# Recurrence of a hybrid decoder step: the norm, the gate, the sample outputs and the row pitch rearranged

## The chip, the cores and the metric

One Trainium2 chip, one of its cores. The metric is the device time of one launch in microseconds; less is better. TensorE is called PE, VectorE DVE, ScalarE ACT, GpSimd POOL, SyncE SP.

## What is computed

A decoder trunk of two layers for 512 prompt tokens and 8 sample tokens (520 columns), model width 1024. Each layer is half-step SwiGLU FFN (width 2816), token mixer, half-step FFN, each with RMSNorm and shift, scale and gate from a conditioning vector. Layer 0 mixes by a gated linear recurrence of 8 heads (state 128 x 128), layer 1 by latent attention. The part that the change touches:

```python
def gla_tokens(q, k, v, logg, S0):          # the 8 sample tokens, one step each
    def step(S, inp):
        qt, kt, vt, gt = inp
        S = jnp.exp(gt)[..., None] * S + kt[..., :, None] * vt[..., None, :]
        return S, jnp.einsum('bhk,bhkv->bhv', qt, S)

def hgrn_layer(h, mix, a, lb, w_in, g_out, w_out):
    q, f, i, g = jnp.split(h @ w_in, 4, axis=-1)
    log_forget = jnp.logaddexp(jnp.log(lb), jnp.log1p(-lb) + jax.nn.log_sigmoid(ff))
    k = (1.0 - lb) * jax.nn.sigmoid(-ff)
    o, S = mix(a, heads(jax.nn.silu(q)), heads(k), heads(i), heads(log_forget))
    o = rmsnorm(o, g_out.reshape(HG_HEADS, HG_DV)).reshape(Bn, T, -1)
    return (o * jax.nn.silu(g)) @ w_out, S

x = x + 0.5 * mods[:, 0, 2] * swiglu(mod(x, 0), w_ffn_gu[l, 0], w_ffn_down[l, 0])
h = mod(x, 1)
y, S = hgrn_layer(h, ...)
x = x + mods[:, 1, 2] * y
x = x + 0.5 * mods[:, 2, 2] * swiglu(mod(x, 2), w_ffn_gu[l, 1], w_ffn_down[l, 1])
```

## The kernel before

Activations lie with features on the 128 partitions and the 520 tokens along the row; a width of 1024 is 8 chunks (k). Every large product is made in three passes from high and low halves (`passes`, L715 to L717): high weight by high activation, high by low, low by high. A tile is one k step of one output chunk: two column halves (260, and 260 or 262 with two columns that carry the shift) by three passes, 6 matmuls. The normed activations are `hn_hi`/`hn_lo` (layer 0 and its FFNs, and part of the hidden values of each second FFN half) and `hnb_hi`/`hnb_lo` (layer 1), rows of `NX` = 522 words, one row a k step; hidden values are `hid_hi`/`hid_lo`, rows of 520 words.

Weights come in slots of 128 x 2048 words: SP queues the DMA into `raw` (4 buffers in turn), ACT rounds it to `w_hi` (`split_hi`, L1459), DVE makes `w_lo` = raw - w_hi (`split_lo`, L1904), PE waits for that in `split`. Between weight slots lie slots of the modulation matrices (`ada`, L746): four matmuls of 256 columns side by side, each in 32 columns of the array; after four such slots ACT copies the result to `rows`, PE transposes it (`ada_comb`, L760, event "comb") and DVE adds it to the modulation table (`add_mods`).

The recurrence is one head after another. Each engine's program goes through the same list of events (`hgrn_events`, for the last head `last_events`; `project_events` for the first projection); the order in that list is the order of the instructions on every engine, written by hand. While head h recurs, the tiles of head h+1's projection ("tiles", 32 per head: c = 0 query, 1 forget, 2 value, 3 gate; in the last head 32 tiles of the output projection, "first_out") stand between its steps, as cover. The events of a head: "vt" transposes v; eight "level" products, after each of which DVE multiplies queries and keys and masks into `attn` (L2225 to L2247); the next level waits for `level_ready`; "finish" 0, 1, 3 end the next head's query, forget and key, and gate; "outer" makes k v for four samples (ACT copies to `kvo`, DVE updates the sample states `ss`, L2271); "outs" gives the sample outputs (L1055); "kt" transposes k; "state" multiplies, DVE makes the chunk states `st` (L2254, L2256); "out" gives the head's output (L1047, L1049; the fifth matmul waits for `st`). The head's RMSNorm: "square" on ACT, "stat" sums on PE, ACT takes the root, "invert" is DVE's reciprocal (L2204), "scale" multiplies by it (L2207, L2208), "gain" by gain and gate (L2211), "halves" splits to `o_hi`/`o_lo` (L1929, L1930). Psum banks 4 and 5 alternate for these products (`att`): ACT or DVE must have read a bank before it is used again.

After the last head, `second_out` makes the rest of the output projection: 8 chunks (c) of tiles k = 4 to 7; chunk c needs the residual of chunk c - 2 in x (`x_upd`), which DVE adds (`residual`, L2036 to L2041), and then ACT and DVE prepare the next stage's `hn`.

Of the kernel before, what the change touches and what calls it, by code (L numbers as in the profile page):

```python
# [32 lines left out]
NX = NT + 2  # L33
HIDDEN = (slice(0, HT), slice(HT, NT))
# [94 lines left out]
def hgrn_events(slab, normed=True, scaled=True):  # L129
# [5 lines left out]
    norm = lambda kind: g(kind) if normed else []  # L135
    scale = lambda kind: g(kind, 2) if scaled else []
    comb = g("comb") if slab == ADA_S - 2 else []
    return (g("vt") + t(0, 3) + g("level", 0) + scale("scale") + t(3, 3) + g("level", 1) + scale("gain") + t(6, 3)
            + g("level", 2) + scale("halves") + g("finish", 0)
            + t(9, 3) + g("level", 3) + t(12, 2) + g("outer", 0) + t(14, 2) + ada(0) + g("level", 4) + g("finish", 1)  # L140
            + norm("square") + t(16, 2) + g("level", 5) + t(18, 2) + g("outer", 1) + t(20, 2) + g("level", 6) + norm("stat") + t(22, 2)
            + g("level", 7) + t(24, 2) + g("outs", normed) + g("kt") + t(26, 2) + g("state")
            + t(28, 2) + norm("invert") + g("out") + t(30, 2) + ada(1) + comb + g("finish", 3) + g("end"))


def last_events():

    t = lambda a, n: [("first_out", a, n)]
    g = lambda kind, j=0: [(kind, j, 0)]
    norm = lambda j: g("scale", j) + g("gain", j) + g("halves", j)  # L150
    return (g("vt") + t(0, 2) + g("level", 0) + g("scale", 2) + t(2, 2) + g("level", 1) + g("gain", 2) + t(4, 2) + g("level", 2)
            + g("halves", 2) + t(6, 2)
            + g("level", 3) + t(8, 2) + g("outer", 0) + t(10, 2) + g("level", 4) + g("square", 1) + t(12, 2) + g("level", 5)
            + t(14, 2) + g("ada", 2) + g("outer", 1) + t(16, 2) + g("level", 6) + g("stat") + t(18, 2) + g("level", 7)
            + g("outs", True) + t(20, 2) + g("kt") + t(22, 2) + g("state") + g("invert") + g("out") + norm(1)
            + t(24, 2) + g("end") + g("square", 2) + t(26, 2) + g("stat") + g("stats") + g("invert") + norm(0) + t(28, 4)
            + g("ada", 3) + g("comb"))


def project_events():  # L160
    return [("fresh", 0, 16), ("finish", 0, 0), ("ada", 0, 0), ("ada", 1, 0), ("finish", 1, 0), ("tiles", 16, 16),
            ("ada", 2, 0), ("ada", 3, 0), ("comb", 0, 0), ("finish", 3, 0)]


def build(nc, a, y_prompt, y_sample, st_prompt, st_sample, ckv_prompt, kr_prompt, ckv_sample, kr_sample):
    ctx = ExitStack()
    with ctx:
# [23 lines left out]
        def sem(name):  # L191
# [5 lines left out]
        hn_hi = place("hn_hi", [P, KD, NX], F32R)  # L197
        hn_lo = place("hn_lo", [P, KD, NX], F32R)
# [63 lines left out]
            ar, ("hnb_hi", [P, KD, NX], F32R), ("hnb_lo", [P, KD, NX], F32R), ("hx_hi", [P, MFA - KD, NT], F32R),  # L262
# [4 lines left out]
        after_hnb = ar + (2 * 4 * KD * NX + 63) // 64 * 64  # L267
# [427 lines left out]
        def _(pe):  # L695
# [242 lines left out]
            def hgrn_step(events, q, first):  # L938
# [8 lines left out]
                for kind, j, n in events:  # L947
# [86 lines left out]
                    elif kind == "state":  # L1034
                        out, done = att()
                        other = T.n["att"] % 2
                        pe.wait_ge(att_read[other], T.at(f"att{other}", 1))
# [13 lines left out]
                    elif kind == "outs":  # L1051
                        out, done = att()
                        pe.wait_ge(ss_done, T.at("head", 3, 2))
                        for b in range(NS):
                            mm = pe.matmul(out[:, b:b + 1], ss[:, q, b, :], qs[:, q, NP + b:NP + b + 1],  # L1055
                                           start=True, stop=True)
                        if j:
                            mm = pe.matmul(out[:, NS:2 * NS], ones[:], s1[:, NP:NT], start=True, stop=True)
# [34 lines left out]
            hgrn_step(hgrn_events(0, False, False), 0, False)  # L1093
            hgrn_step(hgrn_events(2, True, False), 1, False)
            hgrn_step(hgrn_events(0), 0, False)
            per = {"slot": 8, "lo": 4, "ada": 1, "comb": 1, "proj": 2, "att": 32, "att0": 16, "att1": 16, "level": 16,
                   "head": 2, "ns": 2}
            with T.loop(pe, 2, per):
                for q in (1, 0):
                    hgrn_step(hgrn_events(2 * q), q, False)  # L1100
# [342 lines left out]
        def _(act):  # L1443
# [18 lines left out]
            def ada(slab):  # L1462
                split_hi()
# [91 lines left out]
            def second_out(xh):  # L1555
                for c in range(KD):
                    if c % 4 == 0:
                        split_hi()
                        T.add("slot")
                    x_square(c, updated(c))  # L1560
                    scaled(c, xh)
                T.add("res", KD)

            def hgrn_step(events, q, h):
# [6 lines left out]
                for kind, j, n in events:  # L1571
                    if kind in ("tiles", "fresh"):
                        if j in (0, LATE) or n == 16:
                            split_hi()
                        for c in range(4):
                            if not j < 8 * (c + 1) <= j + n:
                                continue
                            if c == 0:
                                if kind == "fresh":
                                    x_root_of()  # L1580
                                act.wait_ge(q_read, T.at("proj", 1))
# [12 lines left out]
                    elif kind == "finish" and j == 3:  # L1594
# [3 lines left out]
                        hn = 0 if h is None else h + 1  # L1598
                        act.activation(sgx.unsqueeze(1), gg[:, bass.ds(hn, 1), :], ACT.Sigmoid, bias=bcol[:, 4:5]
                                       ).then_inc(act_part, 1)  # L1600
                        T.add("proj")
                    elif kind == "first_out":
                        if j in (0, 24):
# [5 lines left out]
                    elif kind == "ada":  # L1609
                        ada(j)  # L1610
# [1027 lines left out]
```

## Time and profile before

| what | us |
|---|---|
| median of 3 runs | 2469.06 (2468.73 to 2470.11) |
| the profiled execution, its own time | 2469.06 |
| its span in the profile | 2467.5 |
| PE busy | 2368.5 (96%) |
| DVE busy | 1220.7 (49%) |
| ACT busy | 672.3 (27%) |
| the recurrence (first head's transposes to the end of the output projection) | about 491 to 868 |

Busy time of PE is that of overlapping matmuls, so a stream is read by how many of them a stretch holds, and a gap by PE's list of waits. PEld is the weight load of PE. "PEclk", the first number after the engines in a row of stretches, is the share of 2.4 GHz that was granted on average; at 0.5 it is 1.2 GHz. Times are from the start of the span.

### The profile page before, as it was taken

Reading aid. Unit: us, or ns where it says so; the run is one execution under the profiler, and the core shown is the slowest. Engines: PE = TensorE matmul, PEld = TensorE weight load, DVE = VectorE, ACT = ScalarE, POOL = GpSimd, SP = SyncE. Lnnn points to the kernel's source line nnn. Section 1 sums busy time; section 2 is a strip of 40 time slices with the busy share of each in tenths; the row PEclk is TensorE's granted clock in tenths of the full one; section 3 lists DMA queues with packets and bytes.
Section 4 is the critical chain, followed back from the end, with each engine's and each line's share of the span. In section 5 each row is a group of like instructions: output and inputs, shape, how many; then the busy total and the mean of one; then the engine's idle time right before and its main releaser. Section 6 shows DMA issues by size and latency. Waiting matters only on the chain.

```text
span 2467.5 us, 45676 instructions
## 1 busy us (share of the span) xinstructions
PE 2368.5 (96%) x19640; PEld 2241.6 (91%) x19640; DVE 1220.7 (49%) x2261; ACT 672.3 (27%) x833; POOL 50.5 (2%) x75
## 2 busy tenths in 40 slices
PE   6999999999999899999999999999888989999999
PEld 4999999899998799999999999999666679999998
DVE  4443345466767754434465443445554426443443
ACT  3222122223333322212243221213433323211213
POOL 1000000000000000000000000000000100000000
PEclk8999999999999999999999999999899979999999
DMA  7553352443433344434334533222213513223322
GB/s 260 184 169 112 128 171 86 140 148 111 133 113 125 104 138 154 144 106 159 122 94 140 176 132 107 86 71 76 75 40 118 221 41 92 87 73 106 95 66 72
DMA packets 315302, 294.54 MB, mean 119 GB/s; under 512 B 15550, under 2 KB 286101, under 8 KB 314130
## 3 DMA queue, kind: packets, MB, share of 16 engines
q1 hardware_dynamic: 308880, 260.41, 32.6%
q0 software_dynamic: 6112, 31.75, 3.4%
q8 instruction: 114, 1.87, 0.3%
q14 instruction: 34, 0.28, 0.0%
q10 hardware_dynamic: 162, 0.23, 0.0%
HBM read 284.83 MB, written 7.51 MB: 118 GB/s over the span
## 4 chain that ended last, share of the span: by engine, by line
PE 87%; DVE 8%; ACT 2%; issue 1%; DMA 1%; SPq 0%; DVEq 0%; ACTq 0%
PE ps L715 25%; PE ps L717 24%; PE ps L716 24%; PE ps L746 3%; PE ps L1019 2%; DVE w_lo L1904 1%; PE ps L1342 1%; PE ps L1321 1%; PE ps L1268 1%; PE ps L1363 1%; PE ps L1269 1%; PE ps L1289 1%; ACT w_hi L1459 1%; PE ps L1025 1%; PE ps L1055 1%
## 5 line engine op out<-in xcount | busy, mean ns | idle before, releaser
L715 PE MATMUL ps<-hn_hi,w_hi 128*128 128x260 f32 (+1 forms) x2608 | 761.1, 292 | 10.3 <-DVE w_lo L1904 4.7
L717 PE MATMUL ps<-hn_hi,w_lo 128*128 128x260 f32 (+1 forms) x2608 | 743.0, 285 | 0.0
L716 PE MATMUL ps<-hn_lo,w_hi 128*128 128x260 f32 (+1 forms) x2608 | 742.9, 285 | 0.0
L1904 DVE TENSOR_TENSOR w_lo<-raw,w_hi 128x2048 fp32r<-128x2048 f32 (+5 forms) x201 | 381.3, 1899 | 334.0 <-ACT w_hi L1459 331.7
L715 PEld LDWEIGHTS ps<-hn_hi,w_hi 128*128 128x128 f32 x2608 | 495.4, 190 | 30.0 <-issue 19.8
L716 PEld LDWEIGHTS ps<-hn_lo,w_hi 128*128 128x128 f32 x2608 | 497.0, 191 | 1.6 <-issue 1.4
L717 PEld LDWEIGHTS ps<-hn_hi,w_lo 128*128 128x128 f32 x2608 | 495.1, 190 | 0.0
L1459 ACT ACTIVATE w_hi<-raw 128x2048 fp32r<-128x2048 f32 (+4 forms) x193 | 318.9, 1654 | 584.7 <-DMA raw<-in_w_ffn_gu 384.0
L715 PE MATMUL ps<-hnb_hi,w_hi 128*128 128x260 f32 (+1 forms) x1456 | 416.2, 286 | 2.2 <-DVE zr L2354 1.8
L717 PE MATMUL ps<-hnb_hi,w_lo 128*128 128x260 f32 (+1 forms) x1456 | 415.5, 285 | 0.0
L716 PE MATMUL ps<-hnb_lo,w_hi 128*128 128x260 f32 (+1 forms) x1456 | 413.3, 284 | 0.0
L715 PEld LDWEIGHTS ps<-hnb_hi,w_hi 128*128 128x128 f32 x1456 | 276.1, 190 | 5.8 <-issue 2.9
L716 PEld LDWEIGHTS ps<-hnb_lo,w_hi 128*128 128x128 f32 x1456 | 276.0, 190 | 0.1
L717 PEld LDWEIGHTS ps<-hnb_hi,w_lo 128*128 128x128 f32 x1456 | 275.6, 189 | 0.0
L1999 DVE COPY bcol<-ps 128x1 f32<-128x1 f32 x214 | 32.8, 153 | 381.6 <-PE ps L717 381.4
L715 PE MATMUL ps<-hid_hi,w_hi 128*128 128x260 f32 x704 | 199.1, 283 | 0.0
L716 PE MATMUL ps<-hid_lo,w_hi 128*128 128x260 f32 x704 | 198.8, 282 | 0.0
L717 PE MATMUL ps<-hid_hi,w_lo 128*128 128x260 f32 x704 | 198.7, 282 | 0.0
L1516 ACT ACTIVATE sg<-sg,bcol 128x520 f32<-128x520 f32 x88 | 64.3, 731 | 486.7 <-DVE sg L2012 486.7
L715 PEld LDWEIGHTS ps<-hid_hi,w_hi 128*128 128x128 f32 x704 | 132.3, 188 | 0.8 <-issue 0.8
L717 PEld LDWEIGHTS ps<-hid_hi,w_lo 128*128 128x128 f32 x704 | 132.5, 188 | 0.0
L716 PEld LDWEIGHTS ps<-hid_lo,w_hi 128*128 128x128 f32 x704 | 132.5, 188 | 0.0
(368 smaller groups left out, 2762.8 us busy)
## 6 DMA issues: line engine op xcount, KB each, us to landing
raw<-in_w_ffn_gu SPq DMA_DIRECT2D x176, 512.0 KB
raw<-in_w_ada SPq DMA_DIRECT2D x144, 512.0 KB
raw<-in_w_ffn_down SPq DMA_DIRECT2D x96, 384.0 KB
raw<-in_hg_w_in SPq DMA_DIRECT2D x32, 512.0 KB
raw<-in_w_ffn_down SPq DMA_DIRECT2D x32, 256.0 KB
raw<-in_kv_w_ada SPq DMA_DIRECT2D x16, 512.0 KB
ss<-in_state_hgrn POOLq DMA_DIRECT2D x8, 512.0 KB, 9.2
out<-ss POOLq DMA_DIRECT2D x8, 512.0 KB, 3.6
```

What stands on the lines that cost most here:

```text
L715: pe.matmul(out, wh, xh[:, half], start=start, stop=False)
L716: pe.matmul(out, wh, xl[:, half], start=False, stop=False)
L717: return pe.matmul(out, wl, xh[:, half], start=False, stop=stop)
L746: mm = pe.matmul(ps[g * GW:(g + 1) * GW, 6, 0:ADA_W], scz[:, k, :], w[:, kk, g * ADA_W:(g + 1) * ADA_W], start=(k == 0), stop=(k == KD - 1 ...
L1019: mm = pe.matmul(later(out[:, s], j), kk[:, q, s], later(qs[:, q, s], j), start=True, stop=True)
L1025: mm = pe.matmul(out[:, b * P:(b + 1) * P], v, ident, start=True, stop=True)
L1055: mm = pe.matmul(out[:, b:b + 1], ss[:, q, b, :], qs[:, q, NP + b:NP + b + 1], start=True, stop=True)
L1268: pe.matmul(ps[:, 4 + b, 0:n], qn[:, s, t * P:(t + 1) * P], kn[:, s, 0:n], start=True, stop=False)
L1459: act.activation(w_hi[:, r, 0:n], raw[r][:, 0:n], ACT.Copy).then_inc(hi_done, 1)
L1516: act.activation(sg[:, b, :], sg[:, b, :], ACT.Silu, bias=bcol[:, b:b + 1]).then_inc(silu_done, 1)
L1904: ins = dve.tensor_tensor(w_lo[r][:, c], raw[r][:, c], w_hi[:, r, c], ALU.subtract)
L1999: return dve.tensor_copy(bcol[:, n:n + 1], ps[:, 2 * m + 1, HT:HT + 1])
```

## The change

Four parts. **Rows:** `hn` and `hnb` rows are 524 words instead of 522 (`ROW`). **Order of a head:** the reciprocal of the norm stands behind the last level, scale behind the sample outputs, gain and halves behind the head's output; the gate ("finish" 3) stands behind level 0 of the following head, as do the modulation transposes ("comb") ahead of it; the loop has three rounds of two heads instead of two. **Sample outputs:** the queries are the stationary operand (32 columns of `qs`, the last 8 of them the samples) and the states of two samples the moving one, four matmuls in four column groups; the outputs lie on a diagonal, so ACT copies 256 columns to `kvo`, PE transposes them (event "turn") and ACT picks every 33rd or 34th column. **Last turn and output projection:** the same order, the modulation transposes go behind six tiles of `second_out`, and the splits of the last weight slots between its chunks. In the first projection the second slot's split is made behind the root of the norm.

```diff
+ROW = NX + 2
...
-            + norm("square") + t(16, 2) + g("level", 5) + t(18, 2) + g("outer", 1) + t(20, 2) + g("level", 6) + norm("stat") + t(22, 2)
-            + g("level", 7) + t(24, 2) + g("outs", normed) + g("kt") + t(26, 2) + g("state")
-            + t(28, 2) + norm("invert") + g("out") + t(30, 2) + ada(1) + comb + g("finish", 3) + g("end"))
+    return (g("vt") + t(0, 3) + comb + g("level", 0) + g("finish", 3) + t(3, 3) + g("level", 1) + t(6, 3) + g("level", 2)
+            + g("finish", 0) + t(9, 3) + g("level", 3) + t(12, 2) + g("outer", 0) + t(14, 2) + ada(0) + g("level", 4)
+            + g("finish", 1) + norm("square") + t(16, 2) + g("level", 5) + t(18, 2) + g("outer", 1) + t(20, 2) + g("level", 6)
+            + norm("stat") + t(22, 2) + g("level", 7) + norm("invert") + t(24, 2) + g("kt") + g("outs", normed)
+            + norm("scale") + t(26, 2) + g("turn") + g("state") + t(28, 2) + g("out") + norm("gain") + norm("halves")
+            + t(30, 2) + ada(1) + g("end"))
...
-            + g("outs", True) + t(20, 2) + g("kt") + t(22, 2) + g("state") + g("invert") + g("out") + norm(1)
-            + t(24, 2) + g("end") + g("square", 2) + t(26, 2) + g("stat") + g("stats") + g("invert") + norm(0) + t(28, 4)
-            + g("ada", 3) + g("comb"))
+            + g("invert", 1) + t(20, 2) + g("kt") + g("outs", True) + g("scale", 1) + t(22, 2) + g("turn") + g("state")
+            + g("ahead") + g("out") + g("gain", 1) + g("halves", 1) + g("end") + g("square", 0, 1) + t(24, 2) + g("stat")
+            + g("stats") + t(26, 2) + g("invert") + t(28, 4) + g("scale") + g("gain") + g("halves") + g("ada", 3, 2))
...
-        hn_hi = place("hn_hi", [P, KD, NX], F32R)
-        hn_lo = place("hn_lo", [P, KD, NX], F32R)
+        hn_hi = place("hn_hi", [P, KD, ROW], F32R)
+        hn_lo = place("hn_lo", [P, KD, ROW], F32R)
...
+                pe.wait_ge(head_hi, H - 1)
                 for c in range(2):
                     for k in range(4, 7):
                         out_tile(c, k, 4)
+                ada_comb()
                 pe.wait_ge(head_hi, H)
...
-                        for b in range(NS):
-                            mm = pe.matmul(out[:, b:b + 1], ss[:, q, b, :], qs[:, q, NP + b:NP + b + 1],
-                                           start=True, stop=True)
+                        for g in range(CG):
+                            mm = pe.matmul(out[g * GW:(g + 1) * GW, 0:2 * P], qs[:, q, NT - GW:NT],
+                                           ss[:, q, 2 * g:2 * g + 2, :].rearrange("p b v -> p (b v)"), start=True, stop=True,
+                                           tile_position=(0, g * GW))
...
+                    elif kind == "turn":
+                        out, done = att()
+                        other = T.n["att"] % 2
+                        pe.wait_ge(att_read[other], T.at(f"att{other}", 1))
+                        for e in range(2):
+                            mm = pe.transpose(out[:, e * P:(e + 1) * P], kvo[:, e, :], ident)
...
                                 if kind == "fresh":
                                     x_root_of()
+                                    split_hi()
...
                                 if kind == "fresh":
                                     norm(hn_hi, hn_lo)
+                                    split_lo()
...
                 for c in range(KD):
-                    if c % 4 == 0:
+                    out_chunk(c)
+                    if c == 1:
+                        add_mods(col)
+                    if c in (1, 4, 6):
                         split_lo()
-                    out_chunk(c)
```

DVE, the end of the last head's turn: level 7 masked into `attn`, a residual chunk (`x`), the states (`st`), the norm of head 6 (`sgs` holds root and reciprocal, `s_118` the scaled head, `o_hi`/`o_lo` its halves). Before:

```order
L2247 COPY_PREDICATED attn<-lmask,ps 128x4x64
L2036 TENSOR_TENSOR t_77<-ps,gate 128x8
L2039 SCALAR_TENSOR_TENSOR x<-ps,gate,x 128x260
L2039 SCALAR_TENSOR_TENSOR x<-ps,gate,x 128x252
L2041 TENSOR_TENSOR x<-x,t_77 128x8
L2254 COPY st<-ps 128x128
L2256 SCALAR_TENSOR_TENSOR st<-st,tot,ps 128x128 x3
L2204 RECIPROCAL sgs<-sgs 128x512
L2207 RECIPROCAL sgs<-sgs 128x8
L2208 TENSOR_TENSOR s_118<-og,sgs 128x520
L2211 SCALAR_TENSOR_TENSOR s_118<-s_118,vec,gg 128x520
L1929 CAST o_hi<-s_118 128x520
```

Now:

```order
L2266 COPY_PREDICATED attn<-lmask,ps 128x4x64
L2223 RECIPROCAL sgs<-sgs 128x512
L2226 RECIPROCAL sgs<-sgs 128x8
L2227 TENSOR_TENSOR s_118<-og,sgs 128x520
L2049 TENSOR_TENSOR t_77<-ps,gate 128x8
L2052 SCALAR_TENSOR_TENSOR x<-ps,gate,x 128x260
L2052 SCALAR_TENSOR_TENSOR x<-ps,gate,x 128x252
L2054 TENSOR_TENSOR x<-x,t_77 128x8
L2273 COPY st<-ps 128x128
L2275 SCALAR_TENSOR_TENSOR st<-st,tot,ps 128x128 x3
L2230 SCALAR_TENSOR_TENSOR s_118<-s_118,vec,gg 128x520
```

Both reciprocals and the scale (L2226, L2227 now) have moved ahead of the chunk and the states; the same move, without the chunk, is made in every head of the loop, where the low halves of a weight slot (`w_lo`) follow the states before and now.

ACT, the first projection: root of the norm, sigmoids of query and forget, high halves of the second weight slot (`w_hi<-raw_53`). Before:

```order
L1498 ACTIVATE root_72<-ps,eps 128x8
L1500 ACTIVATE root<-ps,eps 128x520
L1582 ACT_TABLE_LOAD
L1582 ACTIVATE sgs<-qs,bcol 128x520
L1585 ACTIVATE sgs<-s_118,bcol 128x520
L1586 ACTIVATE s_118<-s_118,bcol 128x520
L1459 ACTIVATE w_hi<-raw_53 128x2048
```

Now:

```order
L1503 ACTIVATE root_72<-ps,eps 128x8
L1505 ACTIVATE root<-ps,eps 128x520
L1463 ACTIVATE w_hi<-raw_53 128x2048
L1588 ACT_TABLE_LOAD
L1588 ACTIVATE sgs<-qs,bcol 128x520
L1591 ACTIVATE sgs<-s_118,bcol 128x520
L1592 ACTIVATE s_118<-s_118,bcol 128x520
```

The high halves have moved ahead of the table load and the three sigmoids.

PE, a middle head: sample outputs (`ss` by `qs`), sum of squares of the samples (`s_118`), transposes of k. Before:

```order
L716 MATMUL ps<-hn_lo,w_hi 128x262
L717 MATMUL ps<-hn_hi,w_lo_58 128x262
L1055 MATMUL ps<-qs,ss 128x1 x8
L1058 MATMUL ps<-s_118,ones 128x8
L1032 MATMUL ps<-cst,kk 128x128 x4
L715 MATMUL ps<-hn_hi,w_hi 128x260
L716 MATMUL ps<-hn_lo,w_hi 128x260
```

Now:

```order
L1028 REGISTER_ALU
L942 REGISTER_ALU
L1032 MATMUL ps<-cst,kk 128x128 x4
L1051 REGISTER_ALU
L1053 MATMUL ps<-ss,qs 32x256 x4
L1057 MATMUL ps<-s_118,ones 128x8
L713 MATMUL ps<-hn_hi,w_hi 128x260
```

Eight matmuls of one column have become four of 256 columns on 32 partitions of output, behind the transposes of k.

## Rows read from the trace of the kernel before

**Rows 1.** busy us, share and instructions of each engine, whole span (part 1 of the page)

```profile
PE 2368.5 (96%) x19640; PEld 2241.6 (91%) x19640; DVE 1220.7 (49%) x2261; ACT 672.3 (27%) x833; POOL 50.5 (2%) x75
```

**Rows 2.** costliest groups (part 5 of the page): busy, mean ns; idle before

```profile
L715 PE MATMUL ps<-hn_hi,w_hi 128*128 128x260 f32 (+1 forms) x2608 | 761.1, 292 | 10.3 <-DVE w_lo L1904 4.7
...
L715 PE MATMUL ps<-hnb_hi,w_hi 128*128 128x260 f32 (+1 forms) x1456 | 416.2, 286 | 2.2 <-DVE zr L2354 1.8
```

**Rows 3.** stretches: us, then busy us of PE, PEld, DVE, ACT, POOL; clock, DMA

```profile
657.40:700.00 42.60, 42.36 (x366) 40.18 (x365) 30.44 (x67) 15.35 (x24) 2.35 (x3) 1.00 0.40 128
...
784.60:838.00 53.40, 45.16 (x353) 40.92 (x352) 40.16 (x92) 16.43 (x25) 2.02 (x3) 0.94 0.28 98
838.00:873.00 35.00, 30.41 (x233) 29.67 (x233) 27.24 (x63) 13.76 (x18) 0.00 (x0) 0.95 0.36 118
```

**Rows 4.** PE's waits from 784 to 870: us in total, times, longest

```profile
PE ps L715 <- DVE x L2041: 4.6, 3, 2.6
...
PE ps L1047 <- DVE st L2256: 1.5, 1, 1.5
...
PE ps L1019 <- DVE attn L2247: 0.3, 1, 0.3
```

**Rows 5.** PE's waits from 440 to 488

```profile
PE ps L715 <- DVE w_lo L1904: 4.7, 1, 4.7
```

**Rows 6.** PE's waits from 488 to 860

```profile
PE ps L1019 <- DVE qs L2243: 3.1, 5, 1.5
PE ps L760 <- ACT rows L1468: 2.8, 5, 0.7
```

**Rows 7.** stretches of streams: hid (down projection), then hnb (gate and up)

```profile
200.00:269.00 69.00, 69.00 (x577) 69.00 (x574) 23.96 (x40) 13.16 (x9) 0.00 (x0) 1.00 0.36 115
...
2075.00:2209.00 134.00, 134.00 (x1102) 134.00 (x1103) 64.73 (x92) 29.26 (x25) 0.00 (x0) 1.00 0.27 81
```

**Rows 8.** timeline of PE, one chunk on hnb, first matmul of successive k steps

```profile
2100.57 0.28 PE L715 MATMUL ps<-hnb_hi,w_hi 128*128 128x260 f32 x1
...
2101.31 0.28 PE L715 MATMUL ps<-hnb_hi,w_hi 128*128 128x260 f32 x1
...
2102.02 0.28 PE L715 MATMUL ps<-hnb_hi,w_hi 128*128 128x260 f32 x1
```

**Rows 9.** chain of work from 680 to 700: start, us, what

```profile
688.17 1.68 PE ps L1055 x16
...
690.07 0.49 PE ps L1032 x4
```

**Rows 10.** timeline of PE: start, us, engine, line, op, count

```profile
697.23 0.28 PE L717 MATMUL ps<-hn_hi,w_lo 128*128 128x262 f32 x1
697.44 1.07 PE L746 MATMUL ps<-raw,scz 128*32 128x256 f32 x16
698.45 0.66 PE L1011 MATMUL ps<-cst,vv 128*128 128x128 f32 x4
```

**Rows 11.** timeline of ACT and DVE at the first projection

```profile
460.45 0.69 ACT L1500 ACTIVATE root<-ps,eps 128x520 f32<-128x520 f32 x1 [0.61 <-PE ps L782]
...
470.00 1.89 ACT L1459 ACTIVATE w_hi<-raw 128x2048 fp32r<-128x2048 f32 x1
...
471.93 2.29 DVE L1904 TENSOR_TENSOR w_lo<-raw,w_hi 128x2048 fp32r<-128x2048 f32 x1 [2.55 <-ACT w_hi L1459]
```

**Rows 12.** stretches around the first projection

```profile
459.00:463.00 4.00, 4.00 (x30) 3.83 (x29) 2.88 (x7) 2.25 (x3) 0.00 (x0) 1.00 0.04 12
...
474.00:480.00 6.00, 5.72 (x28) 5.72 (x29) 1.08 (x3) 0.00 (x0) 0.00 (x0) 0.55 0.69 216
```

**Rows 13.** timeline of DVE in one head's turn

```profile
662.89 0.70 DVE L2208 TENSOR_TENSOR s<-og,sgs 128x520 f32<-128x520 f32 x1
...
687.57 0.44 DVE L2247 COPY_PREDICATED attn<-lmask,ps 128x256 f32<-128x256 uint32 x1
...
696.83 3.34 DVE L2204 RECIPROCAL sgs<-sgs 128x512 f32<-128x512 f32 x1
```

More of the change, by code:

```diff
@@ L134, in hgrn_events @@
     ada = lambda j: g("ada", slab + j)
[L135 to L140, printed above, removed]
-            + norm("square") + t(16, 2) + g("level", 5) + t(18, 2) + g("outer", 1) + t(20, 2) + g("level", 6) + norm("stat") + t(22, 2)
-            + g("level", 7) + t(24, 2) + g("outs", normed) + g("kt") + t(26, 2) + g("state")
-            + t(28, 2) + norm("invert") + g("out") + t(30, 2) + ada(1) + comb + g("finish", 3) + g("end"))
+    norm = lambda kind: g(kind, 1) if normed else []
@@ L146, in last_events @@
 def last_events():
     t = lambda a, n: [("first_out", a, n)]
[L149 to L154, printed above, removed]
-            + g("outs", True) + t(20, 2) + g("kt") + t(22, 2) + g("state") + g("invert") + g("out") + norm(1)
-            + t(24, 2) + g("end") + g("square", 2) + t(26, 2) + g("stat") + g("stats") + g("invert") + norm(0) + t(28, 4)
-            + g("ada", 3) + g("comb"))
+    g = lambda kind, j=0, n=0: [(kind, j, n)]
@@ L1092, in _ @@
             hgrn_step(project_events(), 1, True)
[L1093 to L1096, printed above, removed]
+            hgrn_step(hgrn_events(0, False), 0, False)
+            per = {"slot": 8, "lo": 4, "ada": 1, "comb": 1, "proj": 2, "att": 34, "att0": 17, "att1": 17, "level": 16,
                    "head": 2, "ns": 2}
-            with T.loop(pe, 2, per):
+            with T.loop(pe, 3, per):
                 for q in (1, 0):
@@ L1460, in split_hi, with ada @@
                 T.add("split")
-            def ada(slab):
-                split_hi()
+            def ada(slab, split=True):
+                if split:
+                    split_hi()
                 if slab == ADA_S - 1:
@@ L1666, in hgrn_step @@
                         act.sem_inc(outs_read, 1)
+                    elif kind == "turn":
+                        src, done, count, read = att()
+                        act.wait_ge(done, count)
+                        for e in range(2):
+                            first = (GW - NS) + e * (P + 1)
+                            mm = act.activation(og[:, bass.ds(h, 1), NP + e:NT:2],
+                                                src[:, first:first + 3 * (GW + 2) + 1:GW + 2].unsqueeze(1), ACT.Copy)
+                        mm.then_inc(read, 1)
                     elif kind == "end":
@@ L2198, in hgrn_step @@
                     elif kind == "ada":
-                        ada_slot()
+                        if n:
+                            T.add("slot")
+                        else:
+                            ada_slot()
                     elif kind in ("stat", "stats"):
@@ L2273, in hgrn_step @@
                         ins.then_inc(ss_done, 1)
-                    elif kind in ("vt", "kt", "out", "outs"):
+                    elif kind in ("vt", "kt", "out", "outs", "turn"):
                         att()
```

81 lines of the change are left out of this document (41 added, 40 removed).

## The prediction

> **What bounds the kernel now.** I read the busy shares first [rows 1]: TensorE (PE) is busy 96% of the span, so only two things can move the end: how long a matmul of the long streams takes, and the gaps and low-clock stretches of PE. The counts by group say what the streams are: 2608 + 1456 triplets of matmuls read hn or hnb [rows 2]. The stretches of the recurrence show PE busy 41 to 42 us of each head's 42, VectorE (DVE) about 30; the last turn and the projection after it (784.6 to 873) are different: PE 45 of 53 and 30 of 35 [rows 3]. The list of PE's waits then gives the gaps: 12.9 us in the last turn and projection, over seven rows from 4.6 to 0.3 [rows 4], 4.7 us once in the first projection [rows 5], and in the whole recurrence with the last turn 2.8 us for the transposes of the modulation rows and 5.7 us for DVE at the levels, over three rows of which the first is 3.1 [rows 6]. The base is the profiled run: span 2467.5, its time 2469.06, which is also the median of the three runs, so a change of the span is added to 2469.06.
>
> **The rows of 524 words.** A row of hn and hnb was 522 words, 2088 bytes, so every second row starts 8 bytes off a multiple of 16; 524 words is 2096 bytes and none does. Rows of hid have 520 words and never did. In the down projection, which reads hid, 69 us hold 577 matmuls, two or three of them begun before: 0.1201 us each; 134 us that read hnb hold 1102 in the same way: 0.1218 [rows 7]. Of the 1.8 ns between, 0.4 is the one column that a tile has more on average (261 for 260, at the granted 2.4 GHz). A row shows where the rest sits: the first matmuls of successive k steps of one chunk start 0.74 and then 0.71 apart, and so on through the chunk, every second step longer [rows 8]. 3 x 4064 [rows 2] = 12,192 matmuls by 1.4 ns are 17 us; nothing hides or is hidden by them, since PE bounds these stages. I take 1.0 ns, 12 us, since two thirds of the triplets read hn, where the steps alternate less plainly. Lower bound 0 (the difference belongs to the down stage, not to the pitch), upper 17. The Trainium skill (SBUF — State Buffer, Specifications) says that SBUF is read in 16-byte lines and each crossing to a new one costs; an estimate by it is 66 lines for 65 in half of the matmuls, 0.8% of 12,192 x 0.1217, that is 11 us. By that rule, the trace agrees: the short steps have the pace of hid.
>
> **Sample outputs.** Per head 8 one-column matmuls of a full 128x128 weight leave (16 records, 1.68 us on the chain). In their place stand 4 matmuls, each in its own 32 columns of the array, 256 columns wide: that is the shape of the modulation matmuls (L746), whose 16 records take 1.01 us [rows 10], so 8 take 0.5. Then two transposes: four of them (L1032) take 0.49 on the chain, so two are 0.25 [rows 9]. 1.68 - 0.75 = 0.93, 8 heads: 7.4 us; I take 7.2. Bounds: 8 and, if the four ran one after the other (4 x 0.38 us), nothing. The Trainium skill (TensorEngine Tiling, Key Properties) says that a change of tiling mode drains TensorE, which speaks against this edit, twice a head. The row prices it: L746 starts 0.21 us after the last matmul of the stream where 0.12 is usual [rows 10]; with 0.2 us a head the sum would be 1.4 us less. ScalarE gets a copy of 256 columns (0.38) and two tiny ones (0.17 each) for one of 0.17: 0.6 us a head on an engine busy 15 of 42 us. The turn waits for that copy; the two tiles ahead of it (1.5 us of PE) cover root and copy (0.27 + 0.4) and two hand-overs of 0.2; without that cover it would be 1 us a head.
>
> **Start of the recurrence.** PE stands still 4.7 us at 469.3 because the low halves of the second weight slot come last: ScalarE is idle from 461.1 to 465.7 but is written to split after both forget sigmoids (470.0 to 471.9), DVE follows until 474.2 [rows 5, 11]. Then the clock is low: 28 matmuls in 474 to 480 where 47 would fit in the 5.7 us that PE works, 2.3 us [rows 12]. Now the high halves are made right after the root: 461.2 to 463.1. The weights are there: from 459 to 463 DMA moved 12 GB/s, so the transfer had ended [rows 12]. DVE makes the low halves after its reciprocal, 464.7 to 467.0, and the query product behind it ends at 467.8 instead of 465.6, the forget product at 468.7 as before. PE reaches the tiles at 469.3: no wait, and the clock should stay. 4.7 + 2.3 = 7.0 us. If one of them slips it costs its lateness; bounds 0 and 7.
>
> **Modulation transposes.** They move behind the first three tiles of the next head (2.3 us of cover for a copy of 0.4). In the recurrence 2.8 us of waits in 5 [rows 6], 0.5 of them in the last turn: 2.3 us.
>
> **Order of the norm on DVE.** Before, the reciprocal (3.34 us) ran behind the state, over the end of the head; gate, scale, gain and halves stood at the start of the next, between the levels, and PE waited there for the products of levels 0 and 1: 5.7 us less the 3.7 of the last turn = 2.0 to 2.1 [rows 4, 6]. These go: at the start only the gate is left, behind level 0. What is late next is the state. From the end of level 7 on PE (686.5) PE now has tiles 1.54, transposes 0.39, outputs 0.7, tiles 1.54, turn 0.3, state 0.81, tiles 1.54, first output 0.14: it wants the states at 693.4. DVE ends level 7 at 688.0, reciprocal to 691.4, small reciprocal, its hand-over and scale (0.70 of it) 1.05 to 692.4, states 1.44 to 693.9, 0.1 to hand over [rows 13]: PE waits 0.5 us in each of six heads, 3 us. Bounds 0 and 8 (1.3 each, if the sample root comes late). Gain and halves (2.1) and the gate product then run behind the low halves, until 0.7 us after the next head's first transposes; DVE is ready for level 0 three us later. The low halves for the next slot are ready 2 us before PE asks.
>
> **The last turn and the output projection.** Here only two tiles stand between levels, and DVE has residual chunks (1.15 us each) too. Before, PE waited 12.9 us [rows 4] and lost 6% of 53 us and 5% of 35 to the low clock, 5 us, in three stretches [rows 3]. Walking the new order with the same durations, from the first transposes as zero: the gate sigmoid is behind transposes copy, split (1.9) and table load (1.28), so DVE can add the gate only at 5.3; level 2 waits 1.9; level 5, behind two half splits and three chunks, 2.2; the states are 3.0 late instead of 1.5, since reciprocal, scale and a chunk stand ahead of them [rows 4, 13]; the square of head 7 0.2 instead of 2.6; comb none; the wait of 2.6 for the first chunk of the projection becomes 0.8, but two splits of 2.3 us have moved from ahead of the chunks to between them, and chunks 2 to 7 and the next stage wait 0.5, 0.8, 1.0, 1.8 and 0.7. That is 12.9 again. I count one low stretch less, 1.7 us. Bounds: -3 and +6.
>
> **Sum.** 12 + 7.2 + 7.0 + 2.3 + 2.1 - 3.0 + 1.7 = 29.3 us, 2439.8.
>
> **Rivals.** (a) The pitch gives nothing and the pace of hid comes from its stage: 29.3 - 12 = 17.3, 2451.8. For it: the alternation is visible in one stage only by hundredths; against: its period is exactly one row. (b) The waits on the states are larger, since DVE reaches the reciprocal later than I let it: 1.3 us a head and 3 lost in the last turn, 8 - 3 + 4.7 = 9.7 us worse, 2449.5. (c) The stall at the start stays, because the query product is 2.2 us later and something behind it now comes last: 2446.8. (d) Better than worked out: pitch 17, states never late, the last turn +6: 29.3 + 5 + 3 + 4.3 = 41.6, 2427.5. (e) Slower: the states in front of PE become the bound of each head. The place is the fifth matmul of the output; the price is the 3.0 us of the last turn plus a low-clock stretch as long as after the 4.7 us stall, 3.4 us lost, in six heads: 38.4 against a gain of 32.3 without the 3 us: 6.1 us slower, 2475.2. It decides from 5.4 us a head on; against it speaks that DVE is idle 12 of 42 us. (f) The edits do not do what they say (a releaser not shown stands behind each): 2466 to 2472.
>
> **How the numbers follow.** Forecast, 2432 to 2446: 0.50. (a) 0.14, (b) 0.13, (c) 0.07, (d) 0.08, (e) 0.04, (f) 0.04. The range from 2426 to 2454 takes in forecast, (a) to (d), with what may combine left out. A measurement tells about 0.2%, 4.9 us, from no change: faster 0.92, within 0.04, slower 0.04.
>
> **What would show it.** Pitch: stretches of 2075 to 2209 in the profile after at 0.1205 us a matmul instead of 0.1217, and even steps. Outputs: a chain piece of 8 records near 0.5 us and one of 2 transposes. Start: no PE wait for w_lo near 469, clock 1.0. Heads: waits for the levels gone, a wait of the output matmul for st of about 0.5 us six times. Last turn: about 13 us of waits, at level 2, level 5, states and chunks. Wrong if the pace of hnb is unchanged, if the states are late by over a microsecond a head, or if the clock falls inside the heads.

## The result and the profile after

| kernel | median, us | lowest to highest | ratio to before, 95% interval |
|---|---|---|---|
| before | 2469.25 | 2466.77 to 2472.12 | |
| after | 2465.70 | 2461.16 to 2467.57 | 0.9984, 0.9976 to 0.9991 |

The change is worth 3.6 us, within 0.2% of no change; the forecast was 2439.8 with a range down to 2426 and up to 2454. The profiled execution of after took 2467.04, span 2465.4. The 27 us that are missing are a question of place first. The table splits each profiled span at three matmuls of PE: the first transposes of v (the recurrence begins), the first matmul that reads `o_hi` (the last head's turn begins), the first that reads `hnb_hi` (layer 1 begins).

| us of each profiled span | to first v | seven heads | last turn, projection, FFN | layer 1 |
|---|---|---|---|---|
| before | 491.1 | 292.6 | 518.0 | 1165.8 |
| after | 482.8 | 314.7 | 514.6 | 1153.3 |
| difference | -8.3 | +22.1 | -3.4 | -12.5 |

So the start brought what was forecast, layer 1 more than its share of it, and the heads took it back. (The 1456 triplets on hnb at the 1.0 ns of the forecast are 4.4 us; the longer rows alone, experiment 6, shorten layer 1 by 8.9. Not all of the 12.5 need come from the change: experiment 9 says how far profiles differ there.) First the engines of the whole span (busy us, share, instructions), which answer to [rows 1]:

```profile
PE 2357.0 (96%) x19592; PEld 2224.4 (90%) x19592; DVE 1222.1 (50%) x2261; ACT 682.1 (28%) x853; POOL 50.5 (2%) x75
```

PE is busy 11.5 us less and the span is only 2.1 shorter, so PE now stands still 9.4 us more. Its waits in after, from 490 to 790 and then from 783 to 880 (us in total, times, longest), beside [rows 6] and [rows 4]:

```profile
PE ps L1019 <- DVE qs L2262: 17.6, 7, 2.8
...
PE ps L1019 <- DVE qs L2262: 7.8, 2, 6.0
PE ps L1045 <- DVE st L2275: 2.5, 1, 2.5
PE ps L713 <- DVE x L2054: 2.4, 4, 0.8
```

One wait in each of the seven heads, 2.5 us on average, at a level product, and one of 6.0 in the last turn. The waits for `rows` of [rows 6] are gone, and the level waits of 3.1 us in 5 have given way to these. What the late level stands behind is in the waits of DVE and of ACT over the same seven heads, again from after:

```profile
DVE gg L2201 <- ACT sgs L1604: 31.2, 7, 4.8
...
ACT w_hi L1463 <- DMA raw<-in_hg_w_in: 32.3, 7, 6.9
```

DVE waits 4.5 us a head for the gate sigmoid (L1604), and ACT 4.6 us a head for the transfer of the weights that it is to split. The timeline of one head of after puts the two in a row (start, us, engine, line, operation; in brackets the idle time ahead and what ended it). The transposes of v start this head at 618.96:

```profile
618.06 1.34 SPq L490 DMA_DIRECT2D raw<-in_hg_w_in  x2
...
618.96 0.66 PE L1011 MATMUL ps<-cst,vv 128*128 128x128 f32 x4
...
619.66 0.60 ACT L1646 ACTIVATE vn<-ps 128x512 f32<-128x512 f32 x1 [1.05 <-PE ps L1011]
...
624.45 1.92 ACT L1463 ACTIVATE w_hi<-raw 128x2048 fp32r<-128x2048 f32 x1 [4.19 <-DMA raw<-in_hg_w_in]
...
626.38 1.28 ACT L1604 ACT_TABLE_LOAD   x1
627.67 0.73 ACT L1604 ACTIVATE sgs<-gg,bcol 128x520 f32 x1
...
628.58 0.76 DVE L2201 SCALAR_TENSOR_TENSOR gg<-gg,bcol,sgs 128x520 f32 x1 [4.59 <-ACT sgs L1604]
629.25 0.42 DVE L2258 TENSOR_TENSOR tot<-fg 128x256 f32<-128x256 f32 x1
629.71 0.43 DVE L2260 TENSOR_TENSOR kk<-kk,fg 128x256 f32<-128x256 f32 x1
630.05 0.42 DVE L2262 TENSOR_TENSOR qs<-qs,fg 128x256 f32<-128x256 f32 x1
...
630.53 1.10 PE L1019 MATMUL ps<-qs,kk 128*128 128x64 f32 x8 [2.62 <-DVE qs L2262]
```

The reader is to follow it backwards. PE waits for the queries of level 2 (630.05). PE had made level 1's product by 625.7, three us before DVE went on, but DVE's queue holds the gate product ahead, and that waits for the gate sigmoid. The sigmoid is ready to run from 620.3, since its input, the gate's psum, was read at 619.39; but on ACT's queue it stands behind the split of the next weight slot, and the split waits until 624.45, as SP issued its transfer only at 618.06. The gate has nothing to do with these weights. Before, the sigmoid stood ahead of the split. This is the timeline of ACT in a head of before whose transposes start at 657.07:

```profile
658.61 1.28 ACT L1599 ACT_TABLE_LOAD   x1 [1.94 <-DVE gg L2169]
659.90 0.73 ACT L1599 ACTIVATE sgs<-gg,bcol 128x520 f32 x1
660.54 0.58 ACT L1640 ACTIVATE vn<-ps 128x512 f32<-128x512 f32 x1
661.02 1.91 ACT L1459 ACTIVATE w_hi<-raw 128x2048 fp32r<-128x2048 f32 x1
```

The waits of PE are less than half of the loss. Stretches of after (us, then busy us of PE, PEld, DVE, ACT, POOL; clock, DMA share, GB/s): behind the first head's waits, behind the wait of 630.5, and the seven heads:

```profile
496.00:502.00 6.00, 6.00 (x29) 6.00 (x30) 5.08 (x10) 0.73 (x1) 0.00 (x0) 0.50 0.00 0
...
631.50:634.90 3.40, 3.40 (x19) 3.40 (x18) 3.37 (x8) 0.73 (x1) 0.00 (x0) 0.52 0.00 0
...
490.00:790.00 300.00, 282.12 (x2323) 263.28 (x2323) 196.98 (x434) 110.13 (x178) 14.09 (x18) 0.95 0.37 116
```

Behind the wait PE works through the next stretch at a granted clock of about 0.5, the level of 1.2 GHz, before 2.4 comes back; all seven heads have such a stretch, each right behind its wait. The account of the heads, over the same 300 us of either profile: PE stands still 17.9 us against 6.4 in before (busy 293.57, clock 1.00), 11.5 more; the mean clock of 0.95 leaves 5% of 300 undone, 15 us more; the new sample outputs take back 4.6 (experiment 8). 11.5 + 15 - 4.6 = 21.9, where the table has 22.1.

### The profile page after: what moved, and what is told of

Same layout as the page of the kernel before. It is cut to its first block, busy times and chain, and to the rows that moved or that the text cites. A ratio compares the mean times of both kernels' runs of the same rounds, so it can differ in the third digit from the quotient of the medians.

```text
span 2465.4 us, 45754 instructions
## 1 busy us (share of the span) xinstructions
PE 2357.0 (96%) x19592; PEld 2224.4 (90%) x19592; DVE 1222.1 (50%) x2261; ACT 682.1 (28%) x853; POOL 50.5 (2%) x75
## 4 chain that ended last, share of the span: by engine, by line
PE 85%; DVE 7%; DMA 3%; ACT 2%; issue 2%; SPq 0%; DVEq 0%; ACTq 0%
PE ps L713 24%; PE ps L715 24%; PE ps L714 24%; PE ps L744 3%; PE ps L1019 2%; DMA raw<-in_hg_w_in 2%; DVE w_lo L1917 1%; PE ps L1346 1%; PE ps L1325 1%; PE ps L1272 1%; PE ps L1273 1%; PE ps L1367 1%; PE ps L1293 1%; PE ps L1025 1%; DMA raw<-in_w_ada 1%
```

## Experiments

Each kernel is an edit of before or of after, as said; medians of the runs, the interval is that of the ratio to before. Differences to before are taken from before's median beside the same runs (2468.6 or 2468.8), those to after or to another experiment from runs taken at different times. Where the gate is moved, the lists of the last head and of the first projection are changed to match; the diffs here show the list of the loop.

**1. After, with the gate sigmoid ahead of the split.** A new event "gate" directly behind "vt" carries the sigmoid on ACT alone; DVE's gate product stays behind level 0.

```diff
-    return (g("vt") + t(0, 3) + comb + g("level", 0) + g("finish", 3) + ...
+    return (g("vt") + g("gate") + t(0, 3) + comb + g("level", 0) + g("finish", 3) + ...
...
-                    elif kind == "finish" and j == 3:
+                    elif kind == "gate":
                         act.wait_ge(g_read, T.at("proj", 1))
```

> The changed kernel, with one thing moved: on ACT alone the gate's sigmoid stands directly behind the copy of v, ahead of the split of the weight slot; DVE still adds the gate behind level 0. Theory 1 (the sigmoid waits behind a split that waits for its DMA, DVE for the sigmoid, PE for DVE, and the clock falls on the wait): the 17.6 us of waits for level 1 between 490 and 790 and the seven low stretches there (30.7 us at half clock, 15.4 lost) go, the wait of 6.0 in the last turn shrinks to about 2: 2427 to 2433 us. Theory 2 (it is the table load of 1.28 us and the place of the gate behind level 0 that are late, whatever stands on ACT): the load is still there, 2455 to 2465. Theory 3 (the reciprocal ahead of the states sets the pace of a head): no change, 2463 to 2468.

2429.39, ratio 0.9842 (0.9827 to 0.9857): 36 us faster than after by one moved instruction of ACT. The same views, of this kernel: PE's level waits from 440 to 900, then the stretch of the heads.

```profile
PE ps L1019 <- DVE qs L2262: 2.6, 2, 1.7
```

```profile
490.00:790.00 300.00, 297.17 (x2581) 277.08 (x2579) 221.12 (x496) 120.35 (x196) 15.56 (x20) 1.00 0.41 128
```

The seven waits and the low stretches of the heads went together; 258 more matmuls fit in the same 300 us. ACT still waits for the same transfers here (20.2 us in 7), but nothing that anyone needs soon stands behind.

**2. After, with the gate where it was before,** at the end of each head, sigmoid and product.

```diff
-    return (g("vt") + t(0, 3) + comb + g("level", 0) + g("finish", 3) + t(3, 3) + ...
+    return (g("vt") + t(0, 3) + comb + g("level", 0) + t(3, 3) + ...
...
-            + t(30, 2) + ada(1) + g("end"))
+            + t(30, 2) + ada(1) + g("finish", 3) + g("end"))
```

> The changed kernel with the gate (sigmoid on ACT and product on DVE) back at the end of each head, as before; the norm's order, the pitch, the outputs and the start stay changed. Theory 1: the waits of about 2.6 us at level 2 go, 2430 to 2440, with small waits for the levels at the head's start because gate and gain stand late on DVE. Theory 3 (norm order): 2460 to 2468, since that order stays.

2426.78, 0.9834 (0.9819 to 0.9849). The seven heads take 282.0 us, as in experiment 1 (282.1). The rest of the change is worth 42 us when the gate is left alone.

**3. Before, with the gate's move alone.** The opposite edit: "finish" 3 behind level 0, all else as before.

```diff
-            + ... + ada(1) + comb + g("finish", 3) + g("end"))
+            + ... + ada(1) + comb + g("end"))
...
-    return (g("vt") + t(0, 3) + g("level", 0) + scale("scale") + ...
+    return (g("vt") + t(0, 3) + g("level", 0) + g("finish", 3) + scale("scale") + ...
```

> The kernel before with one thing changed: the gate moves behind level 0 of the next head. Theory 1: the whole loss appears by itself, a wait of 2 to 3 us and a low-clock stretch in each head, 2495 to 2508. Theory 3 (norm order is to blame): 2467 to 2472.

2502.67, 1.014 (1.0125 to 1.0156): this one move costs 33.9 us by itself. In the seven heads of this kernel, PE's waits for the levels, the stretch of the heads, and the stretches behind two of the waits (1.9 us and 3.4 us long):

```profile
PE ps L1019 <- DVE qs L2242: 17.0, 9, 3.9
```

```profile
490.00:790.00 300.00, 280.71 (x2364) 265.27 (x2357) 193.01 (x424) 98.94 (x158) 14.11 (x18) 0.97 0.38 125
...
587.50:593.00 5.50, 4.74 (x40) 4.54 (x39) 5.40 (x12) 0.73 (x1) 0.00 (x0) 1.00 0.00 0
632.50:637.00 4.50, 4.50 (x22) 4.50 (x23) 4.34 (x10) 0.73 (x1) 0.00 (x0) 0.50 0.02 4
```

17.0 us of level waits, nearly after's 17.6, and the heads grow by 22.2 us (314.8 against 292.6). PE stands still 12.9 us more than in before over these 300 us, and the clock of 0.97 takes another 9. A low stretch in each head had been expected; it followed the waits of 3.0 us and more, in three heads, and not those of 1.9 and less. Undone in after and done alone in before, the move gives the same sign and, with 38.9 and 33.9, much the same size.

**4. Is it the transfer, or the split's own work?** My prediction had put the split ahead of the sigmoid as 1.9 us of work. Here experiment 1 gets as much work ahead of the sigmoid, without the transfer: three copies into what the sigmoid then overwrites.

```diff
+                        for _ in range(3):
+                            act.activation(sgx.unsqueeze(1), gg[:, bass.ds(h, 1), :], ACT.Copy).then_inc(slow, 1)
...
                         act.activation(sgx.unsqueeze(1), gg[:, bass.ds(h, 1), :], ACT.Sigmoid, bias=bcol[:, 4:5]
```

> The kernel after with the gate sigmoid taken ahead of the split of w_hi on ACT, and three copies of 520 columns (one behind the other, 0.6 to 0.7 us each, some 2 us) put ahead of that sigmoid; they write what the sigmoid then overwrites. So the work that the split's 1.9 us put in front of the sigmoid is there again, and its wait for the weight transfer (4.2 us in a middle head) is not. T1, only the wait for the transfer matters: the sigmoid ends some 5.5 us behind the first transposes, DVE has level 1's products ready at 7.6, PE wants them at 8.8: no wait at level 2, 2426 to 2434, as with the sigmoid first alone (2429.4). T5, any 2 us of ACT work in front of the sigmoid is enough to bring PE's waits and the low clock back: 2445 or more. In between, 2436 to 2444, would say that the cover is thinner than I walk it.

2431.58, 0.9845 (0.9827 to 0.9864). The timeline of ACT in a head whose `vn` is copied at 602.94:

```profile
602.94 0.60 ACT L1652 ACTIVATE vn<-ps 128x512 f32<-128x512 f32 x1 [1.07 <-PE ps L1012]
603.56 2.10 ACT L1606 ACTIVATE sgs<-gg 128x520 f32 x3
605.74 1.28 ACT L1610 ACT_TABLE_LOAD   x1
607.03 0.73 ACT L1610 ACTIVATE sgs<-gg,bcol 128x520 f32 x1
607.82 1.92 ACT L1464 ACTIVATE w_hi<-raw 128x2048 fp32r<-128x2048 f32 x1
```

The sigmoid ends 4.8 us behind the start of the `vn` copy, where it was 8.7 in after. PE has no wait in the heads, and they take 282.0 us. So 2 us of work ahead of the sigmoid cost nothing; with the transfer's wait of 4.2 us in front as well (after), the heads take 32.7 us more. The wait was what decided.

**5. After, with the gate behind level 1** instead of level 0, sigmoid and product, still behind the split.

```diff
-    ... + g("level", 0) + g("finish", 3) + t(3, 3) + g("level", 1) + t(6, 3)
+    ... + g("level", 0) + t(3, 3) + g("level", 1) + g("finish", 3) + t(6, 3)
```

> The changed kernel with the gate one step later on every engine: behind level 1 instead of level 0. ACT's order is untouched where it hurts: the sigmoid still stands behind the split that waits for its weights. Theory 1 (what costs is that DVE's product for level 1 is queued behind the gate, and PE's level 2 behind that product): level 1 now goes ahead of the wait, the sigmoid is there about 9.4 us after the head's first transposes, and PE asks for the next product some 11 us after: 2428 to 2436. Theory 4 (a late sigmoid on ACT delays everything that comes after it on ACT, whatever DVE does): a wait of 2 us a head stays, 2455 to 2466.

2445.23, 0.9899 (0.988 to 0.9919), between the two expectations. PE's waits from 455 to 880 in this kernel:

```profile
PE ps L1019 <- DVE qs L2262: 11.7, 9, 2.2
```

Level 2 is served, and the wait, 1.1 to 1.6 us, moved to level 3, which now stands behind the gate. Two of the heads show that only some of these waits had a low stretch after them; the first stretch stands behind a wait of 1.5 us, the second behind one of 1.1:

```profile
535.50:539.00 3.50, 3.50 (x21) 3.50 (x21) 2.82 (x6) 0.00 (x0) 0.00 (x0) 0.60 0.00 0
579.00:582.00 3.00, 3.00 (x28) 3.00 (x27) 2.74 (x6) 0.14 (x1) 0.00 (x0) 1.00 0.00 0
```

In the heads it was three times low (at 536, 622 and 707) and three times not, and about half of the loss came back. Giving the product another level of slack is not enough while the sigmoid is that late.

**6. Before, with the pitch of 524 words alone.**

```diff
+ROW = NX + 2
...
-        hn_hi = place("hn_hi", [P, KD, NX], F32R)
+        hn_hi = place("hn_hi", [P, KD, ROW], F32R)
```

(and the same for `hn_lo`, `hnb_hi`, `hnb_lo`.)

> The kernel before with rows of hn and hnb of 524 words and nothing else. By the pace of the streams in the changed kernel (0.1203 us a matmul on hnb for 0.1217 before, and 12,192 matmuls): 16 to 18 us less, 2451 to 2453. Rival: the pitch does nothing outside the measured stretches, and the pace there came with a different order of other engines: 2464 to 2470.

2456.58, 0.9944 (0.9931 to 0.9958): 12.2 us, where the streams of after had led me to expect 16 to 18. A stretch of hnb in this kernel, and PE's longest waits from 455 to 880, those of the levels last:

```profile
2066.00:2196.00 130.00, 130.00 (x1084) 130.00 (x1083) 64.24 (x92) 29.15 (x24) 0.00 (x0) 1.00 0.29 83
```

```profile
PE ps L716 <- DVE w_lo L1905: 4.7, 1, 4.7
PE ps L716 <- DVE x L2042: 4.6, 3, 2.7
PE ps L1020 <- DVE qs L2244: 4.3, 7, 1.7
```

1084 matmuls in 130 us, two or three of them begun before: 0.1202, where [rows 7] gave 0.1218, 1.6 ns less. The streams of hn gained as much: 50 us of the FFN behind the recurrence hold 443 matmuls instead of 437. For 12,192 matmuls that would be 19 us. It does not arrive in full: the level waits grew from 3.1 to 4.3 us [rows 6], and the part with the last turn took 518.3 us against 518.0. Its first 86.3 us, in before and then in this kernel:

```profile
783.70:870.00 86.30, 73.47 (x571) 68.61 (x569) 66.63 (x152) 28.13 (x42) 2.02 (x3) 0.94 0.31 105
...
780.30:866.60 86.30, 73.53 (x552) 68.91 (x550) 64.77 (x147) 27.11 (x40) 2.01 (x3) 0.90 0.32 100
```

PE is busy as long but at a lower granted clock, and gets 19 matmuls fewer done, some 2 us. Where DVE sets the pace, a faster PE waits earlier (argued from these lists, not tested), and here the clock fell more as well. The two places account for about half of what is missing; the rest was not traced.

**7. Before, with the second slot's split of the first projection made early, alone.**

```diff
                                     x_root_of()
+                                    split_hi()
...
                                     norm(hn_hi, hn_lo)
+                                    split_lo()
```

> The kernel before with one thing changed: in the first projection both halves of the second weight slot are made right behind the norm's root. By the working of the prediction: 4.7 us of wait and 2.3 us of low clock go, 7.0 less than before, 2461 to 2463. Rival: another wait takes its place, since DVE makes the query product 2.2 us later, 2466 to 2470.

2462.19, 0.9978 (0.9968 to 0.9989): 6.4 us; v's first transposes start 6.9 us earlier (484.2 against 491.1). The stretch from 460 to 490 of this kernel:

```profile
460.00:490.00 30.00, 29.50 (x274) 27.18 (x273) 15.98 (x27) 10.38 (x12) 0.00 (x0) 1.00 0.57 189
```

Clock 1.00, and the wait of 4.7 us for `w_lo` of [rows 5] is gone.

**8. Experiment 2, with the sample outputs as before:** 8 matmuls of one column, no "turn".

```diff
-                        for g in range(CG):
-                            mm = pe.matmul(out[g * GW:(g + 1) * GW, 0:2 * P], qs[:, q, NT - GW:NT], ...
+                        for b in range(NS):
+                            mm = pe.matmul(out[:, b:b + 1], ss[:, q, b, :], qs[:, q, NP + b:NP + b + 1],
```

> The kernel of e2_gate_back with the sample outputs as before (8 one-column matmuls, no turn). In the changed kernel's records the new outputs take 0.57 and the turn 0.22 us of PE where 1.70 stood: 0.9 us a head, so 7.2 us more than e2_gate_back: 2432 to 2436. Rival: the heads are bound elsewhere once the waits are gone and the outputs are free: as e2_gate_back, 2425 to 2429.

2431.44, 0.9857 (0.9842 to 0.9872): the new form is worth 4.7 us by the medians, which lie closer than the runs spread, and 4.6 us in the profiles' seven heads (286.6 against 282.0), 0.65 a head. In the last turn it brings nothing: with the old form the wait for the states there is 1.7 us instead of 2.5, and the part behind the seven heads takes 505.5 us instead of 506.7. The chain of after, in the head before 618:

```profile
609.32 0.44 PE ps L1032 x4
609.75 0.57 PE ps L1053 x8
...
612.19 0.22 PE ps L1064 x2
```

0.57 + 0.22 = 0.79 in place of 1.68 [rows 9] is 0.89, close to the 0.93 predicted; where the other 0.2 a head goes was not found.

**9. Experiments 1 and 2, each with the last turn eased:** scale behind the states, and the second half of the last slot's low halves four tiles later.

```diff
-            ... + g("outs", True) + g("scale", 1) + t(22, 2) + g("turn") + g("state")
+            ... + g("outs", True) + t(22, 2) + g("turn") + g("state") + g("scale", 1)
...
-                        if j in (6, 10):
-                            split_lo(int(j == 10))
+                        if j in (6, 14):
+                            split_lo(int(j == 14))
```

> The kernel of e1_sigmoid_first with the last turn eased on DVE: the scale goes behind the states, and the second half of a weight split from ahead of level 4 to ahead of level 5. The wait for the states (2.5 us) should fall to about 1.4, that of level 5 (1.7) to about 0.5, and the low-clock stretch of 3.4 us go: 2 to 4 us less than e1_sigmoid_first, 2425 to 2428. Rival: the square of the last head takes the wait over, since DVE's chain to it has the same length: no change, 2428 to 2431.

> The kernel after with the gate back at the end of each head and, in the last turn, the scale behind the states and the second half of the last slot's split two chunks later: the two best edits so far together. T1: the last turn's waits fall as in the run where the gate sigmoid was first (2.5 to 1.5 for the states, level 5 without the 1.7), 2 to 3 us: 2423 to 2427. T6: the time of the last turn is set by the low-clock stretches and not by these waits, so it stays at 2426 to 2430. The two overlap, since runs of one kernel lie up to 5 us apart.

On experiment 1: 2425.95, 0.983 (0.9815 to 0.9845). On experiment 2: 2427.17, 0.9823 (0.9805 to 0.9841). PE's waits from 455 to 880 of the first:

```profile
PE ps L1045 <- DVE st L2275: 1.5, 1, 1.5
PE ps L1019 <- DVE qs L2262: 1.5, 2, 0.9
PE ps L999 <- ACT s L1626: 0.8, 1, 0.8
```

The waits moved as meant, and the part from the last turn to layer 1 is 2.5 us shorter in either pair of profiles (504.1 and 504.2 against 506.7). Whether the launch is faster isn't settled: profiles of these kernels differ by 6 us in layer 1, which no edit touches (1153.1 to 1159.0), and on experiment 2 the median did not fall. The four versions of experiments 1, 2 and 9 are 1.6 to 1.8% faster than before; among them the runs choose none.

## Why the prediction was wrong, by its steps

**The step that failed** stands in "The last turn and the output projection": "the gate sigmoid is behind transposes copy, split (1.9) and table load (1.28), so DVE can add the gate only at 5.3", and for the heads in "Order of the norm on DVE": "at the start only the gate is left, behind level 0", after which level waits were to go (+2.1). The order was read rightly: the sigmoid had fallen behind the split. But the split was priced as its 1.9 us of work, and as a thing of the last turn. Its instruction waits for a transfer that SP issues just ahead of the head: 4.2 us in the middle head shown, 32.3 over seven. There the sigmoid ended 9.4 us behind the first transposes. In the last turn, for which the 5.3 was worked out, the transposes start at 797.09 and the split of after is this:

```profile
802.94 1.92 ACT L1463 ACTIVATE w_hi<-raw 128x2048 fp32r<-128x2048 f32 x1 [4.56 <-DMA raw<-in_hg_w_out]
```

The sigmoid ends at 806.90, 9.8 us behind the transposes, and level 2 waits 6.0 instead of 1.9. Instead of 2.1 us gained in the heads, PE stood still 11.5 us more than before (17.6 us of level waits), and the clock took about 15. The prediction had named as a sign of being wrong "if the clock falls inside the heads", and it fell. Experiments 1 to 3 show that the place of the sigmoid is the cause, 4 that it is the transfer and not the work.

For the first projection the prediction made sure that the weights had landed [rows 12]; for the heads it did not. The trace of before had hints: the ACT waits in its seven heads hold this line,

```profile
ACT w_hi L1459 <- DMA raw<-in_hg_w_in: 10.5, 4, 5.2
```

and in the head shown above the split began 3.95 us behind the transposes, straight after the sigmoid and the `vn` copy. In the first two heads the split waited 5.2 and 4.3 us even so, in the later ones 0.6 at most: there sigmoid and copy were the cover under which the transfer landed. Where it did wait, the sigmoid was already through. A cover that is moved away shows the wait that it hid.

**Rows of 524 words.** Predicted 12, bounds 0 and 17; 12.2 alone. In the streams of hnb it is even 1.6 ns a matmul (0.1218 to 0.1202 us): of the 1.8 ns to the pace of hid I had put 0.4 to the extra column, and next to nothing of that is left either. The even steps, asked for under what would show it, are in the timeline of PE of after, the first matmuls of successive k steps of a chunk, 0.72 apart both times ([rows 8]: 0.74 and 0.71):

```profile
2104.96 0.28 PE L713 MATMUL ps<-hnb_hi,w_hi 128*128 128x260 f32 x1
...
2105.68 0.28 PE L713 MATMUL ps<-hnb_hi,w_hi 128*128 128x260 f32 x1
...
2106.40 0.28 PE L713 MATMUL ps<-hnb_hi,w_hi 128*128 128x260 f32 x1
```

But a part was given back in the recurrence (experiment 6), while hn gained as much in the stream as hnb. The caution given, that hn might gain less, was wrong, and that 12 came out is luck. Rival (a) is out. The Trainium skill (SBUF — State Buffer, Specifications) with its 16-byte lines has the sign and the even steps right. The prediction's estimate by it, 66 lines for 65 in half of the matmuls or 0.9 ns each, is below the 1.6 measured, and too high by its own rule: a half of 260 columns shifted by 8 bytes touches 66 lines instead of 65, but one of 262 touches 66 either way.

**Start.** Predicted 7.0, measured 6.4 by medians, 6.9 by the transposes; the stall and the low clock both went. Rival (c) is out.

**Sample outputs.** Predicted 7.2, measured 4.7. The pieces of the chain have the predicted sizes and still leave 0.65 a head instead of 0.93: mis-sized.

**Modulation transposes.** No wait for `rows` is left in after: the 2.3 us of waiting are gone. No run makes this move alone, so that the time fell by as much is not shown.

**States.** Predicted 0.5 us of waiting a head. PE's list for the heads of after has no such row; also in experiment 1, where PE isn't held up by anything else, it has none. The six times 0.5 were too dark, and rivals (b) and (e) are out.

**Last turn.** Predicted 12.9 us of waits, level 2 among them with 1.9. After has 12.7, but in it 6.0 at level 2, again the sigmoid; the chunks of the projection, for which I had given 5.6, wait 2.4. With the sigmoid early (experiment 1) the part from the last turn to layer 1 is 11.3 us shorter than before: this step was forecast at +1.7, with pitch and one head's outputs on top. It was too dark once its failing piece is taken out.

So the steps other than the gate's move sum to more than forecast: 42 us (experiment 2) where 29.3 stood. By the profiles it is 43.3: 8.9 us in the start, 10.5 in the heads, 11.3 in the last turn and behind it, 12.6 in layer 1; the excess is in the last two. The measured 2465.7 lies just below rival (f), 2466 to 2472, "the edits do not do what they say". That was not the case either: nearly all did, and one move, which no rival named, ate them.

## What to carry to other kernels

When an instruction is moved past another on an in-order queue, price the wait of the one that it now stands behind, not only its work: an instruction that splits or copies incoming weights carries the landing time of its transfer, and everything behind it inherits that. Whether a transfer has landed must be asked at the new place, since the old order may have hidden it behind the very instruction that is moved. And a wait of PE can cost more than its length, as the clock may fall behind it: here 11.5 us of added idle time in the heads cost 26.5, and 12.9 in experiment 3 cost 22.

## What the runs showed of the hardware

In the heads, low clock came only behind waits. In after, each of the seven waits of 2.2 to 2.9 us at a level was followed by a low stretch, in the head shown 3.4 us at a granted clock of 0.52; in the heads of experiments 1, 2 and 4, without such waits (490 to 762), it is 1.00. In experiment 5 three waits of 1.5 us were followed by a low stretch and three of 1.1 were not; in experiment 3 waits of 1.9 us were not followed by one. So the length of the wait alone does not say whether the clock falls. A moving operand whose rows begin on multiples of 16 bytes streams at 0.1202 us a matmul of 261 columns, instead of 0.1218 with every second row 8 bytes off.
